# Expert down weights laid with two neighbouring rows per partition

**Trace summary.** One profiled execution on the slowest core, in us unless ns is written; L12 is line 12 of the kernel. 1 busy time (PEld: TensorE's weight loads), 2 busy tenths in 40 slices (PEclk: granted clock), 3 DMA queues, 4 the chain that ended last, 5 costly groups with the idle time before them and its releaser, 6 DMA issues. The chain is left out here.

```text
span 1635.1 us, 21947 instructions
## 1 busy us (share of the span) xinstructions
PE 1595.0 (98%) x9231; PEld 1291.2 (79%) x9231; DVE 975.3 (60%) x772; ACT 800.0 (49%) x699; POOL 48.1 (3%) x111
## 2 busy tenths in 40 slices
PE   8999999999999999989999999999999999998997
PEld 7999898999989998978873478888843788535885
DVE  4555646554455656459871088888810788204985
ACT  5444454443444435447750177777600677104774
POOL 1000000000000001033000000000000000000000
PEclk9999999999999999999999999999999999999999
DMA  9555544465565545388989999999989999999990
GB/s 342 181 181 180 201 141 155 141 207 187 167 208 199 171 165 198 125 309 319 356 331 399 403 409 405 407 409 390 370 349 403 409 409 403 409 403 409 409 400 39
DMA packets 164102, 478.09 MB, mean 292 GB/s; under 512 B 8516, under 2 KB 13732, under 8 KB 164004
## 3 DMA queue, kind: packets, MB, share of 16 engines
q1 hardware_dynamic: 164004, 476.69, 78.1%
HBM read 475.61 MB, written 1.05 MB: 292 GB/s over the span
## 5 line engine op out<-in xcount | busy, mean ns | idle before, releaser
L573 ACT ACTIVATE whi<-raw 128x2048 fp32r<-128x2048 f32 (+1 forms) x206 | 389.5, 1891 | 256.7 <-PE ps L1388 108.0
L946 DVE TENSOR_TENSOR wlo<-raw,whi 128x2048 fp32r<-128x2048 f32 (+1 forms) x116 | 259.0, 2236 | 210.8 <-ACT whi L573 210.7
L1713 PE MATMUL ps<-whi,a_hi 128*128 128x512 f32 x1120 | 352.5, 396 | 9.7 <-DVE a_hi L951 9.7
L951 DVE TENSOR_TENSOR wlo<-raw_more,whi 128x2048 fp32r<-128x2048 f32 x120 | 274.3, 2291 | 42.1 <-ACT whi L573 41.8
L1388 PE MATMUL ps<-a_hi,whi 128*128 128x256 f32 x992 | 281.4, 284 | 0.0
L1388 PE MATMUL ps<-a_hi,wlo 128*128 128x256 f32 x992 | 280.7, 283 | 0.0
L1388 PE MATMUL ps<-a_lo,whi 128*128 128x256 f32 x992 | 280.7, 283 | 0.0
L573 ACT ACTIVATE whi<-raw_more 128x2048 fp32r<-128x2048 f32 x120 | 229.4, 1916 | 50.7 <-PE ps L1742 28.6
L1713 PEld LDWEIGHTS ps<-whi,a_hi 128*128 128x128 f32 x1120 | 209.5, 190 | 56.1 <-DVE wlo L951 9.6
L951 DVE TENSOR_TENSOR wlo<-raw,whi 128x2048 fp32r<-128x2048 f32 x90 | 204.1, 2287 | 77.0 <-ACT whi L573 76.9
L1713 PE MATMUL ps<-wlo,a_hi 128*128 128x512 f32 x560 | 220.5, 394 | 0.0
(11 more groups left out here) (248 smaller groups left out, 1999.6 us busy)
## 6 DMA issues: line engine op xcount, KB each, us to landing
raw_more<-in_w_e_up SPq DMA_DIRECT2D x80, 1024.0 KB, 16.3
raw_more<-in_w_e_gate SPq DMA_DIRECT2D x64, 1024.0 KB, 18.0
raw<-in_w_e_down SPq DMA_DIRECT2D x64, 1024.0 KB, 16.1
raw<-in_w_e_gate SPq DMA_DIRECT2D x48, 1024.0 KB, 18.1
raw_more<-in_w_e_down SPq DMA_DIRECT2D x48, 1024.0 KB, 14.9
raw<-in_w_in SPq DMA_DIRECT2D x32, 1024.0 KB, 5.5
raw<-in_w_e_up SPq DMA_DIRECT2D x32, 1024.0 KB, 17.7
raw<-in_w_xk SPq DMA_DIRECT2D x8, 1024.0 KB, 5.3
```

Source lines behind the costliest of these rows:

```text
L573: return act.activation(dst, src, ACT.Copy, scale=scale)
L946: dve.tensor_tensor(wlo[n % SPL][:, 0:size], raw[n % RAW][:, 0:size], whi[n % SPL][:, 0:size].bitcast(F32), ALU.subtract).then_inc(s["lo_r ...
L951: return dve.tensor_tensor(dst, src, hi.bitcast(F32), ALU.subtract)
L1713: ins = pe.matmul(bank(b0 + c), (heh, hel)[xi][:, kt, :], w[wi][:, k, c * C:(c + 1) * C], start=kt == 0 and n == 0, stop=kt == KD - 1 and ...
```

**Starting point.**

| what | value |
|---|---|
| median of 3 runs | 1637.74 us (1635.88 to 1637.77) |
| the profiled execution's own time | 1636.9 us |
| its span | 1635.1 us |
| mean granted TensorE clock | 0.991 of full speed |
| TensorE matmuls (PE) busy | 1595.0 us, 98% |
| VectorE, ScalarE busy | 975.3 us, 800.0 us |
| packets of the hardware queue | 164004, 476.69 MB |
| down units, issue to landing | 16.1 us (raw), 14.9 us (raw_more), median |

**Task.**

```python
def swiglu(h, wg, wu, wd):
    return (jax.nn.silu(h @ wg) * (h @ wu)) @ wd

def moe_ffn(h, w_router, wg, wu, wd):
    ...
    topv, topi = lax.top_k(logits, TOP_K)
    wts = jax.nn.softmax(topv, axis=-1)
    gate = jnp.sum(jax.nn.one_hot(topi, N_EXPERTS, dtype=jnp.float32) * wts[..., None], axis=1)
    out = jnp.zeros_like(hf)
    for e in range(N_EXPERTS):
        out = out + gate[:, e:e + 1].astype(hf.dtype) * swiglu(hf, wg[e], wu[e], wd[e])
```

**Change tried.** The transfer of a down unit puts rows 2p and 2p+1 of its 256 rows on partition p, in place of rows p and 128+p. Each partition then reads one run of 8192 bytes, where it read two of 4096. The row that meets partition p in slice k of the unit is now 2p+k, so the transpose for slice f takes every second column of a stretch of 256 columns of the product. Gate and up units, the matmuls and the splits stay as they are.

```diff
-                    sp.dma_start(dst, src.rearrange("e (k p) n -> p (e k) n", p=P)).then_inc(moe_loaded[i % MR], 16)
+                    rows_of = "e (p k) n -> p (e k) n" if w == "down" else "e (k p) n -> p (e k) n"
+                    sp.dma_start(dst, src.rearrange(rows_of, p=P)).then_inc(moe_loaded[i % MR], 16)
...
+                def in_pairs(f):
+
+                    first = f // 2 * 2 * P + f % 2
+                    return slice(first, first + 2 * P - 1, 2)
+
                 def light_t(g, v):
...
                     for f in range(2 * GROUPS[g][1]):
-                        ins = pe.transpose(bank(6)[:, f * P:(f + 1) * P], act_t[g % 2][:, f * P:(f + 1) * P], ident[:])
+                        ins = pe.transpose(bank(6)[:, f * P:(f + 1) * P], act_t[g % 2][:, in_pairs(f)], ident[:])
...
                     for f in range(4):
-                        ins = pe.transpose(bank(6)[:, f * P:(f + 1) * P], act_t[j % 2][:, f * P:(f + 1) * P], ident[:])
+                        ins = pe.transpose(bank(6)[:, f * P:(f + 1) * P], act_t[j % 2][:, in_pairs(f)], ident[:])
```

**Outcome.** New time over old: 0.9967, so close to no change.

The changed kernel takes 1631.21 us (median of 8 runs, 1630.08 to 1631.79), the kernel before 1636.81 us (8 runs, 1633.77 to 1638.17). The ratio is 0.9967 with a 95% interval of 0.9956 to 0.9977: 5.6 us by the medians, a third of a per cent, faster.

What follows compares the result with a forecast made beforehand. In the expert stage transfers and TensorE were taken as nearly level, with transfers setting the end of light visits. 1637.7 us less 3.5 us of transfer saving gave about 1634 us, range 1625 to 1640 us.

Steps and rivals of the forecast that it cites:

- Transfers set the end of the light visits: Expert stage: light visits drain the units that lie ready, leaving TensorE gaps where they end, 15 us in three windows.
- The saving per visit and the number of visits: Expert stage: 8192-byte packets save about 1% of transfer time, 1.1 us a visit; three to four visits count, 3 to 4 us.
- The other case it weighed: Expert-stage transfers: if 409 GB/s is a cap whatever the packet, nothing is gained.
- The sum of 3.5 us: Whole kernel: the transfer saving taken off 1637.7 us, giving about 1634 us.
- The strided transposes cost nothing: Transposes' weight loads: every second column, same number of elements, 178 loads of 140 ns each; no cost expected.
- The strongest way to a slower time: Transposes: strided loads take twice as long, 25 us, up to 20 exposed in heavy visits, giving 1657 us; slower: 0.13.

**Why the prediction was right, and where it fell short.**

**The main cause.** The kernel ran in 1631.2 us where it had run in 1636.8, forecast 1634 (1625 to 1640). The cause is that each packet costs 8 to 9 ns beside its bytes. A down unit (1 MB, 256 rows of an expert's down matrix) in 8 packets for each of the 16 transfer engines lands 2.489 us after its forerunner, in 16 packets 2.56 us, and when the same bytes were sent in 32 packets per engine it took 2.711 us and the kernel slowed to 1642.2 us. With the new transfer alone and the old transposes the kernel took 1629.7 us.

**Transfers set the end of the light visits: right.** A visit is the work on one expert, 42 units of weights of which 14 are down units. Five visits are heavy (three passes over split weights), three are light (one pass). The prediction said that light visits drain the units that lie ready, so that TensorE waits where they end. The two traces bear it out: the stretches across the light visits shrank by 2.9, 2.8 and 1.1 us, and the heavy ones grew by 0.04 to 0.17 us. Of the 15 us of TensorE's gaps that it read, 9.7 are three waits at the ends of the light visits.

**The saving per visit and the number of visits: right.** It was estimated as 1.1 us a visit, over three to four visits, 3 to 4 us off the end, from slices of the GB/s row that stood at 403 in place of 409 where 2048-byte packets ran. Measured: 14 down units save 0.071 us each, 1.0 us a visit. All 14 buffers for units were full at about 850 and 1190 us, so what counts is visit 1 and visits 4 to 6: 56 units, 4.0 us worked out. The other case it weighed, that 409 GB/s is a cap whatever the packet, is out: slices of the changed kernel reach 414. Two kernels without clock drops, the one before with sixteen filler matmuls at the end of each light visit (1633.6 us) and the changed one with eight (1629.6 us), differ by 3.9 us. The sixteen ran 0.2 to 0.3 us over at each of their three places, so up to 0.8 us of this is theirs.

**TensorE's clock: the term that the sum lacked.** The prediction saw TensorE's gaps at the ends of the light visits but took them as idle time only. In the kernel before the granted clock fell to 0.5 (1.2 GHz) for 3.4 us around the end of each of three waits of 3.2 to 3.3 us. The first heavy units then run at that clock and are bound by TensorE: two matmuls of 512 columns took 1.05 us there, 0.62 us in the filled kernel. In the changed kernel the waits were 2.5, 1.9 and 3.1 us, and in the profiled execution two of three drops did not come. With the wait filled by matmuls that nobody reads, and the transfers as they were, the kernel before went from 1636.8 to 1633.6 us, so its drops cost about 3 us; filling the changed one gave 1.6 us more (1631.2 to 1629.6). The difference is about 1.6 us by the medians, up to 2.4 with the overrun counted, and it is what the change gained by the clock. It is the remainder of the measured 5.6 us and no second proof of it, and each of these differences is uncertain by 1 us or more. By the Trainium skill, page "TensorE: Matmul & The Clock Gate", section "HAM oscillation — how this bites in real kernels", stalls of TensorE make its clock fall in the midst of a kernel; the traces agree, with drops of 3.4 us here. The drops vary between executions of one kernel: those of the kernel before with a mean granted clock of 0.993 took 1633.7 us at the median (5 of 41), those with 0.990 took 1637.6 (16 of 41). The changed kernel's eight had 0.991 to 0.993, and their times (1630.1 to 1631.8) do not follow it.

**The total is in part luck.** The sum of 3.5 us held transfers alone and came near their share, 3.1 to 3.9 us; the total of 5.6 us is larger by a term that the sum did not have. Of the chances the larger, 0.45, lay on a time within 0.2% of the kernel before and 0.42 on one faster than that; it came out 0.33% faster.

**The strided transposes cost nothing: wrong in the rows, nearly right in the time.** The load of a 128 x 128 block with every second column takes 203 to 207 ns in place of 140. The strongest way to a slower time had put a doubled load at 25 us, up to 20 of them exposed. With the strided transposes and the old transfer the kernel took 1636.5 us, ratio 1.0002 (0.9993 to 1.0011): the loads lie under matmuls, and some 0.1 us a heavy visit comes through. By the Trainium skill, page "Advanced Engine Details and Errata", section "SBUF Cachelines", two accesses to the same 16-byte line are enough for full rate, which a stride of 8 bytes gives. For weight loads of float32 the trace does not agree: 140 ns became 204.

**What to carry to other kernels.**

Where transfers are back to back, count packets as well as bytes: here 8 to 9 ns each, which is 5% of a 4096-byte packet, and a change of which rows share a partition can halve the count at little cost if the other operand can be read with a stride. A saving on transfers that run ahead is cashed only where the buffers run dry, and it adds up from the last time that they were all full. Before a saving is priced by idle time alone, look at the granted clock at the end of each gap.

**What the hardware did that I had not expected.**

- A float32 weight load with a stride of two elements is 46% longer (204 ns for 140), yet it hid behind matmuls.
- Small gains in arrival bought clock: a unit 1.4 us sooner at the end of visit 1 went with a stretch 2.9 us shorter. The drops are not fixed by the length of the last wait alone: with the new transfer alone a wait of 2.2 us had one at its end and a wait of 2.4 us had none, while the changed kernel had none after 2.5 us. Nor does it take a faster transfer to miss one: with the strided transposes and the old transfer a wait was 2.7 us, and there was no drop. In the profiled execution of the new transfer alone a window shows 0.66 where others show 0.83, twice the time at half clock, and this execution took 1633.48 us while that kernel's four others took 1629.07 to 1630.35:

```profile
940.00:950.00 10.00, 9.31 (x34) 7.55 (x35) 8.23 (x6) 7.03 (x6) 0.00 (x0) 0.83 1.03 410
1270.00:1280.00 10.00, 7.65 (x35) 4.33 (x32) 7.28 (x5) 7.83 (x7) 0.00 (x0) 1.00 1.02 408
1480.00:1490.00 10.00, 8.08 (x52) 4.71 (x48) 1.75 (x1) 3.69 (x4) 0.00 (x0) 1.00 1.02 410
1490.00:1500.00 10.00, 8.80 (x26) 7.03 (x27) 7.47 (x6) 6.16 (x6) 0.00 (x0) 0.66 1.03 408
```

- SyncE's issues take anything from 0.37 us to several while transfers are back to back, and those of down units became shorter with half the packets. By the trace's rows from 800 to 1600 us (minimum, median, maximum in ns) the issues of down units took before

```profile
L390 SPq DMA_DIRECT2D raw<-in_w_e_down x56: 372/1180/3926, 860.2 to 1551.4; - x56
L390 SPq DMA_DIRECT2D raw_more<-in_w_e_down x45: 367/1172/3949, 802.7 to 1577.8; - x45
```

and after the change

```profile
L391 SPq DMA_DIRECT2D raw<-in_w_e_down x56: 332/565/3041, 860.3 to 1543.5; - x56
L391 SPq DMA_DIRECT2D raw_more<-in_w_e_down x45: 327/484/3168, 802.8 to 1569.2; - x45
```

  That buys nothing for the other units: gate and up units of 4096-byte packets still land 2.56 us apart.
